# ScalarE table load ahead of the last square at four block ends, and the output in three transfers

### What does this kernel compute?

```python
def rmsnorm(x, g, eps=NORM_EPS):
    xf = x.astype(jnp.float32)
    y = xf * lax.rsqrt(jnp.mean(xf * xf, axis=-1, keepdims=True) + eps)
    return (y * g.astype(jnp.float32)).astype(x.dtype)
...
        x = x + FFN_RES * rmsnorm(swiglu(h, ffn1_w_gate[l], ffn1_w_up[l], ffn1_w_down[l]), ffn1_post_g[l])
...
        x = x + rmsnorm(y, mix_post_g[l])
...
        x = x + FFN_RES * rmsnorm(swiglu(h, ffn2_w_gate[l], ffn2_w_up[l], ffn2_w_down[l]), ffn2_post_g[l])
...
        x = x + (jax.nn.silu(gate) * val) @ w_down[l]
    return rms_norm(x, norm_final)
```

### Which lines change?

At the ends of the first feed-forward layer (f1), of the mixer (mo), of the second feed-forward layer (f2) and of the third block (f3), the load of the table set moves from behind the last tile's square to a place ahead of the wait for the last tile. The other users of `act_gathered_root` keep their load. The result is sent as tiles 0 to 3, 4 to 6 and 7, where it was tiles 0 to 3 and 4 to 7.

```diff
-    def act_gathered_root(self, tag, b, scale, eps):
-        self.act_log_and_exp()
+    def act_gathered_root(self, tag, b, scale, eps, load=True):
+
+        if load:
+            self.act_log_and_exp()
         self.act.wait_ge(*self.s["summed"](tag))
         self.act_root(b["rstd"][:], self.bank[7][:], scale, eps, tag)
...
             if u < KT - 1:
                 self.act_slot()
+            else:
+                self.act_log_and_exp()
             act.wait_ge(*s["projected"](tag, "y", u, 1))
             self.act_scaled_moves(tag, y, self.bank[2 - 2 * (u % 2)], gain, u, b)
...
-        self.act_gathered_root("f1", self.f1["post"], 4.0 / D, 4e-6)
+        self.act_gathered_root("f1", self.f1["post"], 4.0 / D, 4e-6, False)
...
         for u in range(KT):
+            if u == KT - 1:
+                self.act_log_and_exp()
             self.act.wait_ge(*s["projected"]("mo", u))
...
-        self.act_gathered_root("mo", self.mo["post"], 1.0 / D, 1e-6)
+        self.act_gathered_root("mo", self.mo["post"], 1.0 / D, 1e-6, False)
         self.act_swiglu("f2", self.f2, "ffn2_pre_g", "ffn2_post_g", lambda n: s["x_done"]("mo", n))
-        self.act_gathered_root("f2", self.f2["post"], 4.0 / D, 4e-6)
+        self.act_gathered_root("f2", self.f2["post"], 4.0 / D, 4e-6, False)
...
                 self.act_slot()
                 self.act_slot()
+            else:
+                self.act_log_and_exp()
             act.wait_ge(*s["x_done"]("f3", u))
             self.act_square("f3", b["post"], u, self.x[:, u, :])
-        self.act_gathered_root("f3", b["post"], 1.0 / D, 1e-6)
+        self.act_gathered_root("f3", b["post"], 1.0 / D, 1e-6, False)
...
-        for k in (0, 1):
-            sp.wait_ge(*s["x_done"]("fin", (k + 1) * KT // 2 - 1))
-            sp.dma_start(tiles(out)[:, halves[k], :], self.x[:, halves[k], :]).then_inc(*s[f"x{k}_out"].mark())
+        for k, part in enumerate((slice(0, KT // 2), slice(KT // 2, KT - 1), slice(KT - 1, KT))):
+            sp.wait_ge(*s["x_done"]("fin", part.stop - 1))
+            sp.dma_start(tiles(out)[:, part, :], self.x[:, part, :]).then_inc(*s[f"x{k}_out"].mark())
         sp.wait_ge(*s["x0_out"]())
         sp.wait_ge(*s["x1_out"]())
+        sp.wait_ge(*s["x2_out"]())
```

More of the change, by code:

```diff
@@ L255 @@
 TRANSFERS = ("x0_in", "x1_in", "cols_in", "const_in", "slot0_in", "slot1_in", "reset_in", "rwkv_in", "pick_in", "bucket_in", "rb_in",
-             "line_out", "skew_in", "natural_out", "back0_in", "back1_in", "back2_in", "back3_in", "x0_out", "x1_out")
+             "line_out", "skew_in", "natural_out", "back0_in", "back1_in", "back2_in", "back3_in", "x0_out", "x1_out", "x2_out")
 class Kernel:
```

### What does the profiler show before the change?

The page is one execution under the profiler, slowest core; times in us unless marked ns, Lnnn a source line. Parts: engine busy times, 40 slices in busy tenths (PEclk is TensorE's granted clock), DMA queues, the critical chain, the costliest instruction groups (busy, mean ns, idle before and its releaser), DMA issues.

```text
span 2962.3 us, 37752 instructions
## 1 busy us (share of the span) xinstructions
PE 2803.9 (95%) x15800; PEld 2237.8 (76%) x15800; DVE 1275.2 (43%) x2058; ACT 1059.1 (36%) x1613; POOL 1214.7 (41%) x1012
## 2 busy tenths in 40 slices
PE   7999979989989999899989999999989989999998
PEld 5888856669868888688867888888756656788886
DVE  3322045474453220546314443345425886466621
ACT  4222245532342222333223333233435434444422
POOL 5444543230154445455433333333443312455543
PEclk9999999999999999999989999999999999999999
DMA  3222221110012222222212112232221111222222
GB/s 142 100 96 81 95 70 62 63 58 18 29 59 100 100 85 92 93 100 87 100 63 72 64 58 101 86 94 93 78 95 55 62 40 51 72 95 96 90 98 78
DMA packets 39770, 234.57 MB, mean 79 GB/s; under 512 B 4264, under 2 KB 4520, under 8 KB 19120
## 3 DMA queue, kind: packets, MB, share of 16 engines
q1 hardware_dynamic: 37104, 224.66, 22.3%
q10 hardware_dynamic: 2496, 7.50, 0.9%
HBM read 227.86 MB, written 4.28 MB: 78 GB/s over the span
## 4 chain that ended last, share of the span: by engine, by line
PE 84%; DVE 9%; ACT 3%; POOL 2%; issue 1%; DMA 0%; SPq 0%; ACTq 0%; DVEq 0%; POOLq 0%
PE bank L344 82%; PE bank L362 2%; POOL slot_lo L330 1%; DVE h_lo L572 1%; DVE x L586 1%; ACT slot_hi L318 1%; DVE y L584 1%; POOL acc L1966 1%; DVE S L3027 1%; DVE S L3032 1%; DVE st L3034 0%; DMA slot<-in_wstream 0%; ACT L519 0%; DVE qk L2529 0%; DVE AR L584 0%
## 5 line engine op out<-in xcount | busy, mean ns | idle before, releaser
L330 POOL TENSOR_TENSOR slot_lo<-slot,slot_hi 128x512 fp32r<-128x512 f32 (+2 forms) x964 | 1150.6, 1225 | 1669.1 <-ACT slot_hi L318 1669.1
L344 PE MATMUL bank<-h_hi,slot_hi 128*128 128x512 f32 (+1 forms) x1544 | 628.3, 407 | 68.0 <-DVE h_lo L572 39.1
L318 ACT CAST slot_hi<-slot 128x1024 fp32r<-128x1024 f32 (+2 forms) x482 | 426.3, 933 | 538.4 <-PE bank L344 531.8
L344 PE MATMUL bank<-h_hi,slot_lo 128*128 128x512 f32 (+1 forms) x1544 | 609.7, 395 | 0.0
L344 PE MATMUL bank<-h_lo,slot_hi 128*128 128x512 f32 (+1 forms) x1544 | 609.7, 395 | 0.0
L344 PEld LDWEIGHTS bank<-h_hi,slot_hi 128*128 128x128 f32 (+1 forms) x1544 | 293.2, 190 | 164.7 <-issue 63.0
L344 PE MATMUL bank<-xs_hi,slot_hi 128*128 128x512 f32 x896 | 365.8, 408 | 14.5 <-DVE xs_lo L572 14.4
L344 PE MATMUL bank<-xs_hi,slot_lo 128*128 128x512 f32 x896 | 351.3, 392 | 0.0
L344 PE MATMUL bank<-xs_lo,slot_hi 128*128 128x512 f32 x896 | 350.5, 391 | 0.0
L344 PEld LDWEIGHTS bank<-h_hi,slot_lo 128*128 128x128 f32 (+1 forms) x1544 | 293.0, 190 | 65.5 <-issue 0.9
L344 PEld LDWEIGHTS bank<-h_lo,slot_hi 128*128 128x128 f32 (+1 forms) x1544 | 293.9, 190 | 60.9 <-issue 3.5
(11 more groups left out here) (428 smaller groups left out, 3371.6 us busy)
## 6 DMA issues: line engine op xcount, KB each, us to landing
slot<-in_wstream SPq DMA_DIRECT2D x159, 1024.0 KB, 4.9
slot<-in_wstream SPq DMA_DIRECT2D x48, 704.0 KB, 4.2
slot<-in_wstream SPq DMA_DIRECT2D x33, 512.0 KB, 3.6
group_natural<-O ACTq DMA_DIRECT2D x1, 2112.0 KB, 13.8
O<-group_natural ACTq DMA_DIRECT2D x4, 528.0 KB, 10.8
x<-in_x SPq DMA_DIRECT2D x2, 1024.0 KB, 10.9
skew<-bias_by_distance ACTq DMA_DIRECT2D x1, 2048.0 KB, 10.9
out_x<-x SPq DMA_DIRECT2D x2, 1024.0 KB, 4.4
```

Of the source, the lines that this page charges most:

```text
L318: act.copy(self.slot_hi[n % 2][:, half], self.slot[n % 2][:, half]).then_inc(*self.s["slot_hi"].mark(n, k))
L330: ins = pool.tensor_tensor(self.slot_lo[n % 2][:, piece], self.slot[n % 2][:, piece], self.slot_hi[n % 2][:, piece].bitcast(F32), ALU.subt ...
L344: return self.pe.matmul(out, w, rhs, start=start, stop=stop, skip_group_check=True)
```

### What were the times without the change?

| what | value |
| --- | --- |
| time, median of 3 runs | 2965.65 us (2964.62 to 2967.25) |
| the profiled execution's own time, and its span | 2963.6 us, 2962.3 us |
| TensorE matmul busy | 2803.9 us, 95% of the span |
| VectorE, ScalarE, GpSimd busy | 1275.2, 1059.1, 1214.7 us |
| mean granted TensorE clock | 0.982 |
| table loads of line 519 | 17 of 1283 ns |
| chain that ended last, by engine | PE 84%, DVE 9%, ACT 3%, POOL 2%, issue 1% |
| transfers of the result | 2 of 1024 KB, median 4.4 us from issue to landing |

### Did it help?

The kernel needs nearly the same time, 0.2% less.

| what | before | after |
| --- | --- | --- |
| time, median of 22 runs each | 2967.56 us (2964.47 to 2974.34) | 2962.22 us (2958.78 to 2969.21) |
| ratio, with 95% interval | | 0.998 [0.9973, 0.9986] |
| span of the profiled execution | 2962.3 us | 2959.3 us |

In time, the interval is 4.2 to 8.0 us of 2967.56 us; the medians differ by 5.3 us and the two profiled spans by only 3.0 us. Both differences are above the 2.3 us that the prediction summed.

What follows compares the result with a forecast made beforehand. TensorE's matmuls bound the kernel, but at the four changed places the chain runs through last square, table load and root. Gains of 2.1 + 0.1 + 0.1 = 2.3 us from 2965.65 gave 2963.4 us, range 2961.2 to 2965.8.

Steps and rivals of the forecast that it cites:

- The chance of 0.93 for a change within 0.2%: Whole kernel: 0.93 for a time within 0.2%, against 0.05 for faster and 0.02 for slower by over 0.2%.
- A load taken off the path: Ends of first feed-forward layer, mixer and second feed-forward layer: logarithm starts about 0.7 us earlier at each, 2.1 us together.
- The load in its new place: In front of the last tile, ScalarE waits for TensorE, so the load moved there costs nothing.
- At the end of the third block: Load ends at 2950.98, matmuls on the squares at 2950.85, no move between square and load: a gain of 0.1 us.
- The third transfer: Sending of the result: DMA engines are already busy without a gap, so a third transfer brings only 0.1 us.
- The sum, 2.1 + 0.1 + 0.1 = 2.3 us: Whole kernel: three ends, third block's end and third transfer together gain 2.3 us of 2965.65, or 0.08%.
- another table load: Rival at the four ends: one more 1.28 us load before each root, 2970.8 us; no chance of its own given.

### Why was the prediction right about the loads and short in its sum?

The forecast was 2963.4 us, 2.3 us below the first median of before, from 2961.2 to 2965.8. The change measured 2962.22 us, 5.3 us below the larger set's median of 2967.56 (ratio 0.998 [0.9973, 0.9986]). So the time lies in the range, but the gain was more than double what was summed. That the range held it was in part luck: it was laid around 2965.65 us, the median of three runs, and as a gain it reached only to 4.5 us. Counted from 2967.56 us it would have ended at 2963.1 us, above what was measured. The chance of 0.93 for a change within 0.2% was too high for a ratio that sits on that bound.

- **A load taken off the path is not worth its 1.28 us but 0.7 us, since the logarithm also waits for the channel sum.** Right. The stretch from the matmul on the last square to the logarithm fell from 1.84 to 1.16 us at the first layer's end, and ScalarE now idles 0.64 us there until TensorE has the sum. The same 0.67 to 0.68 us came at the mixer and at the second layer, which had been assumed from the first and not read: 2.0 us for three ends.
- **The load in its new place, ahead of the last tile, costs nothing.** Right: behind it ScalarE is idle for 5.0, 3.9, 5.0 and 13.2 us at the four places until the last tile is there.
- **At the end of the third block, where no move stands between square and load, the gain is 0.1 us.** Right: from the matmuls on the last square to the logarithm 1.26 us became 1.16 us.
- **The third transfer brings next to nothing, 0.1 us.** Right in kind: with the three transfers alone and the loads where they were, the ratio was 0.9994 [0.9983, 1.0004], and from VectorE's last tile to the end of the span there were 4.33 us in place of 4.52, so 0.2 us. In the changed kernel's profile the DMA engines are busy at 353 to 403 GB/s without a gap.
- **The sum, 2.1 + 0.1 + 0.1 = 2.3 us, is all there is.** This step failed. It took for granted that work behind the four places only moves forward in time. The change in place against TensorE's clock stood in the sum at nothing. The 45 matmuls around the norm in the middle of the second block, some 320 us behind the nearest early load, fell from 28.3 to 26.1 us, with 9.1 us at half clock in place of 18.0. In the kernel before the norm's 16 matmuls on squares take 10.57 us at a mean granted clock of 0.73, with the loads early 9.21 us at 0.87, behind identical waits. With the loads early and a delay of 1.3 us put in at the end of the second feed-forward layer, ahead of the norm, 10.55 us came back; with a delay of 3.2 us they took 9.21 us.
- **The squares and moves behind the early loads might draw another table load, 1.28 us at each of the four ends.** This did not happen. Both profiles have 31 table loads, and none stands between the early load and the logarithm.

The main cause of the measured outcome, then, is the early loads: alone, with the result still in two transfers, they gave a ratio of 0.9976 [0.9965, 0.9987]. Their gain has two halves: 2.1 us directly (three times 0.68 and once 0.10), and 2.2 us because the earlier work meets TensorE's clock in the second block at another moment, where less of it runs at 1.2 GHz. With about 0.2 us of the third transfer that is 4.5 us, near the low end of the 4.2 to 8.0 us that the interval allows and close to the 4.2 us between two records that agree in attention. The step from 4.5 to the 5.3 us of the medians stays open. The scatter of attention, the stage behind the first layer's end, by up to 5.8 us between records (217.3 to 223.1) is large enough to make it, and the early load lets attention start 0.7 us earlier, but whether that shifts the scatter was not tried.

The Trainium skill, page "ScalarE: Activation LUTs", section "What ACT_TABLE_LOAD costs", gives about 1283 ns for a load, and the trace of the kernel before shows 1283 ns in all 17 loads of logarithm and exponential. The page adds a drain of about 1380 ns and so 2.66 us for every switch to another set. Here the load starts 0.02 us behind the move ahead of it and the logarithm 0.01 us behind the load's end (388.66 + 1.28, then 389.95), and no such drain is seen; by an estimate with the page's 2.66 us four loads are 10.6 us, where 2.1 us were gained directly.

The Trainium skill, page "TensorE: Matmul & The Clock Gate", section "Part 1: The HAM clock gate (the "warmup" mystery)", says that the same kernel runs a different number of matmuls at the lower clock from one run to the next, depending on the clock gate's phase at the kernel's start. The records of attention are of this kind, with 217.3 to 223.1 us for the same matmuls. Those around the norm are steadier than that: 28.2 to 28.3 us in all three records with late loads, and 26.1 us in all three with early loads and no delay, whatever attention took.

### What carries over to other kernels?

A load of a table set behind the last operand's work is worth, once hidden, only the stretch by which it outlasts the other thing that the next instruction waits for: read both ends in the timeline before pricing it. In a kernel where TensorE has short waits with half-clock stretches around them, moving work by a microsecond or two can change a later stage by as much as the change itself gains, either way: here it was 2.2 us. To find such a stage, set the starts of the same matmuls of two traces against each other, and take a second record of each kernel before believing a difference; then put a small delay in to see whether the extra gain follows the place in time. Cutting a transfer in parts gained only 0.2 us here, where the DMA engines were already busy from the first part to the last.

### What did the hardware show that was not expected?

- The same 16 matmuls with the same waits around them took 10.57 us in the kernel before, 9.21 us with the loads early, and 10.55 and 9.21 us with the loads early and 1.3 or 3.2 us of delay put in some 320 us ahead. The order is not one of early and late.
- The stretches at half clock around this norm recur from record to record: 13.7 and 6.8 us in all three records with late loads, three of 3.4 us in all three with early loads and no delay.
- At other places they do not. From 451 to 582 us the mean granted clock was 0.95 in one record of the changed kernel and 0.97 in another, and the stretch of 808 matmuls of which it is part took 220.1 and 217.4 us, with 28.2 and 18.8 us at half clock.
- More time at half clock is not always lost: behind the mixer's root the stretch at 1.2 GHz lasted 20.5 us with early loads and 6.8 + 6.8 us with late ones, and the work up to the second layer's last square took 375.8 us in both. Why it costs nothing there was not looked into.
